# Which engine requests the pages of a block-sparse cache: sample attention of a two-layer decoder step

## The chip, the core and the metric

The kernel runs on one core of a Trainium2 chip. The metric is the device time of one execution in microseconds (us); the times given are medians of several runs. One more execution was profiled, and all views of the trace come from that one.

The engines go by the profile's names: PE is TensorE (PEld its weight loads), DVE is VectorE, ACT is ScalarE, POOL is GpSimd and SP is SyncE. A q behind the name (SPq, POOLq) marks the engine's instruction sequencer, which waits, branches and issues DMAs. L746 is line 746 of the kernel.

## What is computed

One inference step runs through two layers, for a prompt of 256 tokens and for 8 sample sequences of 8 new tokens each. The change touches the sample attention of layer 0 alone. There, 8 heads of mixer A attend to a window of past keys, and 8 heads of mixer B (block-sparse) attend to the best three of eight blocks of 256 past keys, which lie in 128-row pages that a page table names:

```python
page_sums = jnp.sum(pool[:, :, 0].astype(F32), axis=1)
k_mean = page_sums[page_table[:, :nbp * ppb]].reshape(Bd, nbp, ppb, H, hd).sum(axis=2) / MOBA_BLOCK
gate = jnp.einsum('bthe,bnhe->bthn', q.astype(F32), k_mean)
sel, sel_valid = moba_select(gate, qpos // MOBA_BLOCK)
...
kv_sel = pool[phys, :, :, jnp.arange(H)[None, None, :, None, None]]
...
p, _ = softmax_stats(jnp.concatenate([s_sel, s_own], axis=-1), valid)
```

Here `pool` is `cache_moba_kv`, 160 pages of 128 rows with keys and values of 8 heads x 64 (float32), and `page_table` has 16 pages for each of the 8 sequences. The window's cache, `cache_win_kv`, has 2048 rows for each sequence. The kernel reads all 16 pages of each sequence, computes the scores against all of them, and masks the blocks that aren't chosen.

## The kernel before

The program is a row of stages (`phase`), each a block of five instruction streams, with a barrier of all engines behind it. The stage in question is `sample_attention_phase`. It works on the 8 sequences in 4 pairs, one body a pair: the first and the last body are unrolled, the middle two are passes of a loop (`Fori`) that every engine runs for itself.

All cache rows come through one ring, `KV`, of 7 slots with four tiles of 128 rows x 512 float32 each (256 KB a tile). A slot takes one half chunk: four tiles of one sequence of the pair. The keys or values of mixer B for a pair are 16 tiles a sequence, so 8 half chunks of four pages; those of mixer A are 10 tiles a sequence, in 6 half chunks (the last two hold two tiles each, requested in halves of 64 rows). A body requests, in this order: K of mixer B (32 pages), V of mixer A (24 requests), K of mixer A for the next pair (24 requests), V of mixer B (32 pages). The first K of mixer A is requested ahead of the bodies. `load_body` (lines 721 to 732) holds this order, and gives each half chunk its slot and, as `when_free`, the wait until the slot's earlier tiles have been used (`released`, on counts of TensorE's transposes, `k_turned`, and of its products with values, `v_used`).

A page's address is known only from the table. `load_pages` (lines 740 to 746) first loads the page numbers of its tiles from the table `PTAB` in SBUF into registers (line 743), then waits for the slot, then issues a DMA for each page (line 746). It takes `odd`: SyncE calls it with 0 and requests tiles 0 and 2 of a half chunk, GpSimd calls it with 1 and requests tiles 1 and 3. The two streams run the same `load_bodies` beside each other, each with its own waits; only SyncE requests mixer A's tiles (line 773) and the constants (line 779). Tiles of even and odd pages count on different semaphores, `chunk_in[1]` and `chunk_in[2]`, 32 for each half chunk, and `slot_of` (lines 785 to 802) makes TensorE wait for both.

TensorE's order in a body: transpose the K tiles of mixer B (line 833), with the scores a chunk behind (line 814); mixer A's probabilities (line 851) and its products with V (line 860); the same for the K of mixer A of the next pair; mixer B's probabilities and its products with V (line 860); the outputs (line 878). VectorE (line 917) and ScalarE (line 922) copy the transposed keys out of PSUM; VectorE starts on them when the constants are in (`consts_in`, line 1053).

Of the kernel before, what the change touches and what calls it, by code (L numbers as in the profile page):

```python
# [85 lines left out]
def hybrid_step(nc, io, stop=None):  # L86
# [9 lines left out]
    def sem(name):  # L96
        sems.append(nc.alloc_semaphore(name=name))
        return sems[-1]
# [532 lines left out]
    def sample_attention_phase(QS, NATS):  # L631
# [25 lines left out]
        consts_in, table_in, zeroed = sem("consts_in"), sem("table_in"), sem("zeroed")  # L657
# [44 lines left out]
        with nc.Block() as block:  # L702
# [18 lines left out]
            def load_body(eng, load, b, last):  # L721

                for kv, mixer in ((0, 1), (1, 0), (0, 0), (1, 1)):
                    ahead = (kv, mixer) == (0, 0)
                    if last and ahead:
                        continue
                    c0 = FIRST_CHUNK["KV"[kv], mixer] - (START if last and kv == 1 and mixer == 1 else 0)
                    for j in range(len(sizes2[mixer])):
                        n = START + c0 + j

                        load(kv, mixer, (b + 1 if ahead else b) * 2 + j % 2, j // 2, n % SLOTS,
                             lambda b=b, c=c0 + j - SLOTS: released(eng, b, c))

            def load_bodies(eng, load):
                load_body(eng, load, 0, False)
                with eng.Fori(1, NPAIR - 1) as b:
                    load_body(eng, load, b, False)
                load_body(eng, load, NPAIR - 1, True)

            def load_pages(eng, kv, b, chunk, slot, when_free, odd):  # L740

                tiles = range(odd, CHUNKS_B[chunk], 2)
                pages = [eng.value_load(PTAB[0:1, bass.ds(b * NPAGE + 4 * chunk + x, 1)], min_val=0, max_val=NPOOL - 1) for x in tiles]
                when_free()
                for x, page in zip(tiles, pages):
                    eng.dma_start(KV[:, slot, x, :], pool[bass.ds(page, 1), kv].rearrange("o p n -> (o p) n")).then_inc(chunk_in[1 + odd][slot], 16)  # L746

            @block.gpsimd
            def _(gp):
                def load(kv, mixer, b, chunk, slot, when_free):  # L750
                    if mixer == 1:
                        load_pages(gp, kv, b, chunk, slot, when_free, 1)

                gp.wait_ge(table_in, 16)
                load_bodies(gp, load)

            @block.sync
            def _(sp):
                def load(kv, mixer, b, chunk, slot, when_free):
                    if mixer == 1:  # L760
                        load_pages(sp, kv, b, chunk, slot, when_free, 0)
                        return
                    first, n = 4 * chunk, CHUNKS_A[chunk]
                    when_free()
                    parts = 4 // n
                    for t in range(first, first + n):
                        for q in range(parts):
                            rows = P // parts
                            if t < FAR_TILES:
                                src = far[bass.ds(b, 1), kv, t, :, 0:8].rearrange("o m r n -> (o m) r n")  # L770
                            else:
                                src = near[bass.ds(b, 1), kv, t - FAR_TILES, q * rows:(q + 1) * rows].rearrange("o p n -> (o p) n")
                            sp.dma_start(KV[q * rows:(q + 1) * rows, slot, t - first, :], src).then_inc(chunk_in[0][slot], 16)

                sp.dma_start(PTAB[0:1, 0:NB * NPAGE], io["page_table"].rearrange("b n -> (b n)").rearrange("(o n) -> o n", o=1)).then_inc(table_in, 16)
                for j in range(START):
                    load(0, 0, j % 2, j // 2, j, lambda: None)
                for dst, name in ((WB, "win_bias"), (NBIAS, "new_bias"), (HM, "head_mask"), (TSEL, "token_select"), (TIE, "tie")):
                    sp.dma_start(dst[:], io[name]).then_inc(consts_in, 16)
                sp.wait_ge(table_in, 16)  # L780
                load_bodies(sp, load)
# [1817 lines left out]
    def run():  # L2599
        if phase(setup_phase):  # L2600
            return
        with ExitStack() as even:
            stage.append(even)
            QS, NATS = sb("QS", [P, 24, NS]), sb("NATS", [NS, 2048])
            with ExitStack() as prompt:
                stage.append(prompt)
                QKV, NAT = sb("QKV", [P, 24, TOK]), sb("NAT", [P, 3, 2048])
                if phase(norm_and_project, 0, 7, io["w_in_even"], 0, 3 * 2 * W_MIX, 3, copy_to(QKV), True) or done():
                    return
                if phase(kv_rows_phase, QKV, NAT) or phase(prompt_attention_phase, QKV, NAT):  # L2610
                    return
                if phase(keep_samples_phase, QKV, NAT, QS, NATS):
                    return
                stage.pop()
            if phase(sample_attention_phase, QS, NATS):
                return
            stage.pop()
# [157 lines left out]
```

## Time and profile before

| | us |
|---|---|
| median of 3 runs | 2518.68 |
| lowest and highest of them | 2517.49, 2525.24 |
| the profiled execution | 2501.28 |
| its span, from first to last instruction | 2499.8 |
| PE busy in the span | 2122.2 |
| DVE, ACT, POOL busy in the span | 618.8, 366.5, 105.3 |
| SyncE's DMA queue q1: 493.14 MB | 56.2% of 16 engines' span |
| GpSimd's DMA queue q0: 41.43 MB | 4.8% of 16 engines' span |

The page's chain that ended last reaches back only to the last stage, the experts of layer 1, so it says nothing on the stage that the change touches. For that one the views must be asked for its own stretch, from about 250 to 629 us. In them, "busy" leaves out what a sequencer does: SyncE never shows as busy, and its work must be read from its DMA instructions and from its waits.

### The profile page before, as it was taken

Reading aid. Unit: us, or ns where it says so; the run is one execution under the profiler, and the core shown is the slowest. Engines: PE = TensorE matmul, PEld = TensorE weight load, DVE = VectorE, ACT = ScalarE, POOL = GpSimd, SP = SyncE. Lnnn points to the kernel's source line nnn. Section 1 sums busy time; section 2 is a strip of 40 time slices with the busy share of each in tenths; the row PEclk is TensorE's granted clock in tenths of the full one; section 3 lists DMA queues with packets and bytes.
Section 4 is the critical chain, followed back from the end, with each engine's and each line's share of the span. In section 5 each row is a group of like instructions: output and inputs, shape, how many; then the busy total and the mean of one; then the engine's idle time right before and its main releaser. Section 6 shows DMA issues by size and latency. Waiting matters only on the chain. (4 is left out here: it accounts for less than half of the span.)

```text
span 2499.8 us, 53899 instructions
## 1 busy us (share of the span) xinstructions
PE 2122.2 (85%) x23313; PEld 1441.6 (58%) x23313; DVE 618.8 (25%) x1304; ACT 366.5 (15%) x906; POOL 105.3 (4%) x182
## 2 busy tenths in 40 slices
PE   7979498888799998987642895799999999999975
PEld 4745355444477776664432784566686666667643
DVE  2023254343200001032357333221112111111103
ACT  2014132222100001111010110121111011001101
POOL 0000111221000000000100000000000000000001
PEclk9989699899899999977856666899999999999987
DMA  7247799999712313563001003197997879899795
GB/s 260 101 168 285 228 297 313 302 332 299 269 68 101 126 59 101 179 218 120 15 18 26 10 2 88 63 350 303 344 346 270 338 292 373 330 354 383 295 403 180
DMA packets 290386, 538.07 MB, mean 215 GB/s; under 512 B 33077, under 2 KB 83122, under 8 KB 290156
## 3 DMA queue, kind: packets, MB, share of 16 engines
q1 hardware_dynamic: 276982, 493.14, 56.2%
q0 software_dynamic: 12960, 41.43, 4.8%
q8 instruction: 181, 2.97, 0.5%
q14 instruction: 49, 0.40, 0.1%
q10 hardware_dynamic: 214, 0.13, 0.0%
HBM read 520.82 MB, written 13.83 MB: 214 GB/s over the span
## 5 line engine op out<-in xcount | busy, mean ns | idle before, releaser
L2179 PE MATMUL PS<-moe_ring,moe_X 128*32 128x256 f32 (+1 forms) x5376 | 293.2, 368 | 26.3 <-DMA moe_ring<-in_moe_w 19.8
L415 PE MATMUL PS<-H,w_ring 128*128 128x320 f32 (+1 forms) x1008 | 282.8, 444 | 31.1 <-DMA w_ring<-in_w_in_odd 17.6
L2199 PE MATMUL PS<-moe_ring,moe_HT 128*32 128x256 f32 x4224 | 261.6, 381 | 1.6 <-DVE moe_Y L2434 1.3
L415 PEld LDWEIGHTS PS<-H,w_ring 128*128 128x128 f32 (+1 forms) x1008 | 194.7, 194 | 115.7 <-DMA w_ring<-in_w_in_odd 17.9
L2179 PEld LDWEIGHTS PS<-moe_ring,moe_X 128*32 128x32 f32 x5376 | 179.9, 112 | 125.2 <-issue 22.2
L2179 PE MATMUL PS<-moe_ring,H 128*32 128x256 f32 (+1 forms) x3840 | 205.7, 361 | 3.6 <-issue 2.8
L1145 PE MATMUL PS<-H,ffn_ring 128*128 128x320 f32 x704 | 191.7, 436 | 3.5 <-ACT H L240 3.5
L2199 PEld LDWEIGHTS PS<-moe_ring,moe_HT 128*32 128x32 f32 x4224 | 143.9, 111 | 64.8 <-issue 5.1
L833 PE MATMUL PS<-ident,KV 128*128 128x128 f32 x832 | 123.3, 313 | 65.6 <-DVE KTT L917 20.4
L2179 PEld LDWEIGHTS PS<-moe_ring,H 128*32 128x32 f32 x3840 | 131.6, 110 | 66.2 <-issue 4.4
L1145 PEld LDWEIGHTS PS<-H,ffn_ring 128*128 128x128 f32 x704 | 134.8, 192 | 60.1 <-issue 4.9
L833 PEld LDWEIGHTS PS<-ident,KV 128*128 128x128 f32 x832 | 109.6, 162 | 89.2 <-issue 56.5
L2416 DVE TENSOR_TENSOR moe_hid<-moe_silu,PS 128x128 f32<-128x128 f32 x120 | 34.6, 288 | 467.0 <-ACT moe_silu L2316 466.9
L2316 ACT ACTIVATE moe_silu<-PS 128x128 f32<-128x128 f32 (+1 forms) x144 | 38.6, 268 | 658.5 <-PE PS L2179 658.5
L917 DVE COPY KTT<-PS 128x512 f32<-128x512 f32 x104 | 71.9, 692 | 95.1 <-PE PS L833 66.3
L1156 PE MATMUL PS<-ffn_hidden,ffn_ring 128*128 128x320 f32 x352 | 94.9, 432 | 0.0
L746 POOL DMA_DIRECT2D KV<-in_cache_moba_kv x128 | 69.5, 543 | 545.5 <-issue 295.9
L2434 DVE TENSOR_TENSOR moe_Y<-moe_Y,PS 128x256 f32<-128x256 f32 x120 | 50.6, 421 | 154.8 <-PE PS L2199 154.8
L922 ACT ACTIVATE KTT<-PS 128x512 f32<-128x512 f32 x104 | 62.1, 597 | 177.5 <-PE PS L833 177.5
L1156 PEld LDWEIGHTS PS<-ffn_hidden,ffn_ring 128*128 128x128 f32 x352 | 66.9, 190 | 27.9
L1666 PE MATMUL PS<-RH,UU 32*32 32x64 f32 x256 | 25.0, 273 | 50.7 <-DMA UU<-scratch_w 48.5
L2208 PE MATMUL PS<-moe_SL,HN 128*128 128x96 f32 (+3 forms) x336 | 65.8, 328 | 0.0
(451 smaller groups left out, 2098.9 us busy)
## 6 DMA issues: line engine op xcount, KB each, us to landing
moe_ring<-in_moe_w SPq DMA_DIRECT2D x168, 1024.0 KB, 10.4
moe_ring<-in_moe_w SPq DMA_DIRECT2D x40, 2048.0 KB, 15.5
ada_ring<-in_ada_w SPq DMA_DIRECT2D x24, 2048.0 KB, 14.8
KV<-in_cache_win_kv SPq DMA_DIRECT2D x128, 256.0 KB, 8.3
KV<-in_cache_moba_kv POOLq DMA_DIRECT2D x128, 256.0 KB, 6.5
KV<-in_cache_moba_kv SPq DMA_DIRECT2D x128, 256.0 KB, 8.7
ffn_ring<-in_ffn_w SPq DMA_DIRECT2D x14, 2048.0 KB, 13.1
moe_ring<-in_moe_w SPq DMA_DIRECT2D x32, 512.0 KB, 8.5
```

The costliest lines, as they stand in the source:

```text
L415: last = pe.matmul(PS[0:width, banks[g % B], 0:TOK], RING[:, n % R, k, m:m + width], rhs[:, k, :], start=(k == 0), stop=(k == KT - 1))
L746: eng.dma_start(KV[:, slot, x, :], pool[bass.ds(page, 1), kv].rearrange("o p n -> (o p) n")).then_inc(chunk_in[1 + odd][slot], 16)
L833: tr = pe.transpose(PS[:, KBANK[t % 3], i * P:(i + 1) * P], KV[:, slot, x, i * P:(i + 1) * P], ident[:])
L917: copy(KTT[:, chunk % 2, s, :, x * P:(x + 1) * P], PS[:, KBANK[t % 3], :].rearrange("p (i n) -> p i n", n=P)).then_inc(done, 1)
L922: return act.activation(out, in_, ACT.Copy)
L1145: mm = pe.matmul(PS[:, 2 * (f % 2) + w, 0:TOK], RING[:, (n + w) % R, k, m * P:(m + 1) * P], rhs[:, k, :], start=(k == 0), stop=(k == KT - 1))
L1156: mm = pe.matmul(PS[:, 4 + o, 0:TOK], RING[:, n % R, k, o * P:(o + 1) * P], HT[:, k0 + k, :], start=(k0 + k == 0), stop=(k0 + k == FT - 1))
L2179: mm = pe.matmul(PS[32 * j:32 * j + 32, i % 2, 0:2 * w].rearrange("p (a n) -> p a n", a=2), X[:, k, UNIT * u:UNIT * (u + 1)], RING[:, slot ...
L2199: mm = pe.matmul(PS[32 * g:32 * g + 32, 3, 0:256], HT[:, i % 2, 32 * j:32 * j + 32], rows[:, 256 * g:256 * (g + 1)], start=(j == 0), stop= ...
L2208: mm = pe.matmul(PS[:, 4 + k // per, k % per * (512 // per):k % per * (512 // per) + n], HN[0:rows, t, k * P:(k + 1) * P], SL[0:rows, buf, ...
L2316: act.activation(SIL[:, i % 2, 0:w], PS[:, i % 2, 0:w], ACT.Silu).then_inc(silu_done, 1)
L2434: last = dve.tensor_tensor(Y[:, buf, u, :], Y[:, buf, u, :], part, ALU.add)
```

## The change

GpSimd's stream of the stage goes. SyncE requests, for each half chunk of mixer B, tiles 0 and 2 as before, and then tiles 1 and 3, without a second wait for the slot, since it is the same slot. The semaphores and their counts stay, so TensorE's stream is the same.

```diff
-            @block.gpsimd
-            def _(gp):
-                def load(kv, mixer, b, chunk, slot, when_free):
-                    if mixer == 1:
-                        load_pages(gp, kv, b, chunk, slot, when_free, 1)
-
-                gp.wait_ge(table_in, 16)
-                load_bodies(gp, load)
-
             @block.sync
             def _(sp):
                 def load(kv, mixer, b, chunk, slot, when_free):
                     if mixer == 1:
                         load_pages(sp, kv, b, chunk, slot, when_free, 0)
+                        load_pages(sp, kv, b, chunk, slot, lambda: None, 1)
                         return
```

## Rows read from the trace of the kernel before

**Rows 1.** Table by stretches: columns first, then the stage and three parts of it

```profile
core 0: us, PE busy (x) PEld busy (x) DVE busy (x) ACT busy (x) POOL busy (x), PEclk, DMA share, GB/s
250.00:629.00 379.00, 299.64 (x2039) 175.56 (x2035) 151.19 (x239) 99.24 (x203) 69.46 (x128) 0.89 0.95 292
...
473.00:491.00 18.00, 13.10 (x96) 10.75 (x96) 7.88 (x16) 4.78 (x8) 5.76 (x10) 0.72 0.97 337
491.00:527.00 36.00, 31.25 (x211) 18.15 (x202) 20.34 (x30) 10.59 (x22) 1.63 (x4) 0.91 1.06 304
527.00:567.00 40.00, 36.95 (x271) 21.13 (x269) 14.23 (x25) 11.16 (x25) 14.46 (x27) 0.96 1.03 360
```

**Rows 2.** SyncE's waits, 351 to 616 us: total us, times, longest us

```profile
SPq L746 <- PE PS L860: 27.3, 6, 8.1
SPq L773 <- PE PS L833: 3.5, 5, 1.1
SPq L746 <- PE PS L833: 3.5, 2, 2.2
SPq L773 <- PE PS L860: 3.2, 2, 2.0
```

**Rows 3.** SyncE's page instructions, 550.4 to 567.4 us: min/median/max ns, start and end

```profile
L743 SPq FUSED_REGOPS  x15: 152/152/159, 550.5 to 566.1; - x15
...
L743 SPq TENSOR_LOAD <-PTAB x14: 267/268/273, 551.8 to 565.8; - x14
...
L746 SPq DMA_DIRECT2D KV<-in_cache_moba_kv x16: 332/333/660, 550.9 to 567.0; - x16
...
DMA to landing us min/median/max: 4.3/8.0/13.0
```

**Rows 4.** SyncE's DMA instructions in order: start us, length us, requests (xcount)

```profile
254.87 16.37 SPq L773 DMA_DIRECT2D KV<-in_cache_win_kv  x24
...
463.32 0.86 SPq L746 DMA_DIRECT2D KV<-in_cache_moba_kv  x2
...
473.00 17.99 SPq L746 DMA_DIRECT2D KV<-in_cache_moba_kv  x16
...
491.26 35.38 SPq L773 DMA_DIRECT2D KV<-in_cache_win_kv  x48
...
550.89 16.44 SPq L746 DMA_DIRECT2D KV<-in_cache_moba_kv  x16
...
567.38 20.96 SPq L773 DMA_DIRECT2D KV<-in_cache_win_kv  x24
...
614.85 0.86 SPq L746 DMA_DIRECT2D KV<-in_cache_moba_kv  x2
```

**Rows 5.** A pair of GpSimd's requests in the second loop pass: start, length, idle before

```profile
479.56 1.13 POOL L746 DMA_DIRECT2D KV<-in_cache_moba_kv  x2 [1.49 <-issue]
```

**Rows 6.** SyncE's waits, 250 to 351 us

```profile
SPq L746 <- PE PS L833: 19.3, 4, 9.6
SPq L773 <- PE PS L860: 7.4, 2, 7.2
```

**Rows 7.** The start of the stage: GpSimd's first pair of requests, VectorE's first copies

```profile
257.83 1.30 POOL L746 DMA_DIRECT2D KV<-in_cache_moba_kv  x2 [256.35 <-issue]
...
284.61 1.29 DVE L917 COPY KTT<-PS 128x512 f32<-128x512 f32 x2 [28.85 <-DMA TIE<-in_tie]
```

**Rows 8.** TensorE's last work of the stage, in order of time

```profile
622.71 3.65 PE L860 MATMUL PS<-KV,PTB 128*64 128x512 f32 x16 [0.35 <-DMA KV<-in_cache_moba_kv]
627.25 1.04 PE L878 MATMUL PS<-TSEL,ODB 128*128 128x16 f32 x8 [0.88 <-DVE ODB L1036]
```

**Rows 9.** Waits of TensorE's matmuls for DMAs, 351 to 629 us

```profile
PE PS L833 <- DMA KV<-in_cache_win_kv: 7.8, 2, 5.2
...
PE PS L860 <- DMA KV<-in_cache_win_kv: 6.4, 3, 4.3
PE PS L833 <- DMA KV<-in_cache_moba_kv: 6.0, 3, 4.0
```

## Prediction

> **What bounds the kernel now.** The kernel is a row of stages with a barrier of all engines between them, so a stage's own end counts in full. I first took the table by stretches for the sample attention stage, some 250 to 629 us after the start, a 379 us stretch [rows 1]. The reader is to see there that TensorE is busy 299.64 of 379 us and that the DMA share is 0.95: two resources look nearly full, and GpSimd, at 69.46 us, looks idle. DMA also moves more when both queues work: 360 GB/s at 527 to 567, where GpSimd requested 27 pages, against 304 GB/s at 491 to 527, where SyncE requested windows and GpSimd 4 pages [rows 1].
>
> The share of a DMA engine that is taken doesn't say who feeds it, so I went on to SyncE's waits and requests. From 351 to 616 us, while the stage's later tiles are requested, SyncE waited for a free slot for 27.3 + 3.5 + 3.5 + 3.2 = 37.5 us [rows 2]; all the rest of these 264 us it was reading page numbers and issuing. So the SyncE sequencer has 14% to spare, and this is the resource that the change loads.
>
> **What a page costs SyncE.** A page request is a load of the page number (L743: a TENSOR_LOAD of 0.27 us, register work of 0.15 us) and a DMA instruction of 0.333 us [rows 3], with register moves and gaps between them, all in order on one sequencer. The whole is read from stretches without a wait. In the last, unrolled body 16 pages took 16.44 us, counted from the first DMA instruction [rows 4]; the first two loads lie before that, at about 0.55 us each by the parts and their gaps, so (16.44 + 1.1) / 16 = 1.10 us a page. In the loop, where the index is computed from the counter, it is (17.99 + 1.2) / 16 = 1.20 us [rows 4]. GpSimd pays about as much, two pages in 1.13 us of issue after 1.49 us that it waited for nothing shown, 2.62 us [rows 5], so before the change a half chunk of four pages is requested in 2.2 to 2.6 us by two engines. After it, one engine needs 4.4 to 4.8 us. That is 1 MB in 4.8 us, 218 GB/s, below the 304 GB/s that moved with hardly anything but SyncE's queue at work [rows 1]: the pages become bound by their requests.
>
> **Part by part.** (1) GpSimd's 128 page requests go. Nothing in the stage waits for GpSimd but through its pages, so its 69 us of busy time is worth nothing in itself. (2) SyncE gets 128 more loads and requests, queued ahead of the next half chunk's pages and of the window tiles of mixer A, which follow them in its queue; who waits in the end is TensorE, for the slot's semaphores (the sum of both page semaphores' counts is unchanged). Of the 128, 16 belong to the first K pages, 48 to the V pages of the first body and the K and V pages of the last (all unrolled), and 64 to the two loop passes.
>
> The 16 of the first K pages cost 16 x 1.10 = 17.6 us, and I cost them at nothing: ahead of 351 us SyncE waits 19.3 us for slots of page tiles and 7.4 us for values of mixer A to be used [rows 6], and the second wait comes after these pages and ends when TensorE is done, not SyncE. If that cover is gone the end is up to 17.6 us later.
>
> The other 112 come in a stretch in which SyncE has 37.5 us to spare: 48 x 1.10 + 64 x 1.20 = 52.8 + 76.8 = 129.6 us more work. Taken off: the 37.5 us of waits, since SyncE is then behind TensorE and finds its slots free. Also taken off: requests held up by what is queued before them. The last 24 window requests, with GpSimd's pages beside them, took 20.96 us, where the first 24 of the stage took 16.37 us, 4.6 us less [rows 4]. The windows of the two loop passes (35.38 us for 48 in the second [rows 4]) are left as they are. What remains is 129.6 - 37.5 - 4.6 = 87.5 us.
>
> (3) At the start, GpSimd's first four pages (the first two at 257.83) no longer go ahead of the constants; VectorE waits for the last constant, TIE, until 284.61, 28.85 us [rows 7]. Their 1.05 MB at the stage's mean of 292 GB/s [rows 1] is 3.6 us. The value lies between 0 and that; I take 3.6, since VectorE is what holds TensorE there, and the wait of 7.4 us before 351 us [rows 6] ends when TensorE is done, so that SyncE starts the V pages earlier by as much.
>
> (4) The end. Before, the last page was requested by 615.7 us [rows 4] and TensorE's last work of the stage ended at 628.3, 12.6 us later, because TensorE had values of earlier slots left to multiply. After, TensorE waits for the last page: 4.3 us to landing (the shortest of the unrolled K pages [rows 3]), then one chunk of values, 3.65 us, the mask 0.88 and the output 1.04 us [rows 8], together 9.9 us, 2.7 us less.
>
> Sum: 87.5 - 3.6 - 2.7 = 81 us. The profiled execution took 2501.28 us for a span of 2499.8 us, so 2582 us by it; the median of the runs shown is 2518.68 us, 17.4 us above the profiled one, and I add the 81 us to the median: **2600 us**, 3.2% slower.
>
> **Unknown costs.** The second group of two pages of a half chunk has no wait of its own, which saves at most the register work of 0.1 us for each of 56 groups: 0 to 6 us less. At the loop's return SyncE stood from 464.2 to 473.0 us, 8.8 us where two loads need 1.2 [rows 4]; no wait in the rows ended it, and a longer body could make it dearer: 0 to 7.6 us more, and I take 0 more since the one pass shown has it already. TensorE that is starved is granted a lower clock (0.72 at 473 to 491, where it waited for pages, against 0.96 at 527 to 567 [rows 1]); the slower transposes could keep some of SyncE's waits alive. Of 37.5 us I take none and allow a third, 12.5 us, for the upper end. The lower end comes from the page's price: its listed instructions alone sum to 0.27 + 0.15 + 0.33 = 0.75 us; were the gaps half of what I read, 0.95 us a page, the sum is 129.6 - 106.4 = 23 us smaller, +58 us. The upper end is 81 + 12.5 + 7.6 + 3.6 = +105 us.
>
> **A rule against this sum.** The rows say that SyncE issues a 256 KB page in 1.1 to 1.2 us where the DMA engines, at 360 GB/s, move it in 0.73 us [rows 1, 4]. The Trainium skill, page "DMA: Bandwidth & Descriptors", section "Issuing engines are not separate DMA queues", says that requests from several engines run on the same 16 DMA engines and that spreading them saves only the sequencer's time to initiate, "which is usually small relative to the DMA itself". By that rule the change would be about free; the trace disagrees on "small" for this kernel's pages, since each needs a load from memory for its address.
>
> **Rivals.**
> - *The requests are hidden* (no change). The stage is held by the DMA engines and TensorE, both near full [rows 1], and SyncE's pages only need to keep up. Then the stage moves by the start's 3.6 us alone, 2515 us. Against it: SyncE may lose no more than its slack. 37.5 + 4.6 + 3.6 + 2.7 = 48.4 us over 112 pages is 0.43 us a page; above that price the end moves, and the DMA instruction with the load's first part costs 0.6 us.
> - *One order pays* (faster). Now the two queues drift: about the loop's return GpSimd requested pages while SyncE stood until 473.0, and a slot can't be used until both its halves are in. With one queue pages land in the order of use, and TensorE's waits for DMA after 351 us, 7.8 + 6.4 + 6.0 = 20 us [rows 9], would vanish: 2518.7 - 20 - 3.6 = 2495 us. It decides only if a page costs SyncE under 0.43 us, so that it stays ahead; nothing in the rows does.
> - *Half hidden* (slower by less). If loads of page numbers ran under the slot waits that remain, and the loop's return were covered as well, 0.55 us of each of some 60 pages goes, 33 us: 2567 us and less. For it: the first two loads of each half chunk do stand ahead of the wait. Against: with SyncE late there are no waits to run under.
> - *A second loss* (slower by more). TensorE in bursts at the lower clock holds slots, and SyncE waits again; with the cover of the first K pages gone too, 105 + 17.6: 2641 us.
>
> **How the numbers follow.** My case, SyncE's sequencer as the bound with +58 to +105 us, has 0.80; a larger loss 0.05; a smaller one 0.07; no change 0.05; faster 0.03. So slower by over 0.3% 0.92, within 0.3% 0.05, faster 0.03 (0.3% is about what a measurement of this kernel can tell from no change). 0.80 lies within 2577 to 2624; I widen it a little on both sides, to 2568 to 2630, for the part of the neighbours that touches it.
>
> **What would show it.** In the trace of the changed kernel SyncE's waits for slots after 351 us should fall from 37.5 us to a few; its page requests should run 1.1 and 1.2 us apart over 32 and, across V and the next K, 64 pages; TensorE's waits on page DMAs should grow from 6 us to most of 81; a page should land in about 4 us instead of a median of 8 [rows 3]; the DMA share of the stage should fall to about 0.8, and its rate from 292 to 292 x 379 / 460 = 240 GB/s; the constants should land near 281 us. I am wrong if SyncE still waits for slots by tens of us, or if the page's price falls below 0.9 us.

## Result and profile after

The changed kernel takes 2584.24 us (median of 4 runs, 2578.59 to 2591.64), the kernel before 2518.93 us (median of 4, 2517.49 to 2525.24): a ratio of 1.0262, 95% interval 1.0239 to 1.0285. That is 65.3 us more; 81 us were forecast.

A stage's time is taken below from SyncE's request of the page table, its first of the stage, to its first request of the next stage's weights. Before it was 629.52 - 254.51 = 375.0 us, by these two lines of the trace of before:

```profile
254.51 0.31 SPq L775 DMA_DIRECT2D PTAB<-in_page_table  x1
...
629.52 6.22 SPq L363 DMA_DIRECT2D w_ring<-in_w_out_even  x4
```

These are SyncE's DMA instructions after (start, length, requests), in the columns of [rows 4]:

```profile
255.24 0.31 SPq L767 DMA_DIRECT2D PTAB<-in_page_table  x1
...
350.22 74.11 SPq L746 DMA_DIRECT2D KV<-in_cache_moba_kv  x64
424.59 36.59 SPq L765 DMA_DIRECT2D KV<-in_cache_win_kv  x48
462.58 79.05 SPq L746 DMA_DIRECT2D KV<-in_cache_moba_kv  x64
541.89 33.71 SPq L765 DMA_DIRECT2D KV<-in_cache_win_kv  x48
576.99 69.99 SPq L746 DMA_DIRECT2D KV<-in_cache_moba_kv  x64
647.03 14.85 SPq L765 DMA_DIRECT2D KV<-in_cache_win_kv  x24
663.21 34.36 SPq L746 DMA_DIRECT2D KV<-in_cache_moba_kv  x32
710.02 5.87 SPq L363 DMA_DIRECT2D w_ring<-in_w_out_even  x4
```

From 350 us on one request follows the other to the stage's last page, with hardly a hole. The stage takes 710.02 - 255.24 = 454.8 us, 79.8 us more in the two profiled executions. SyncE's waits for slots in it, from 349 to 698 us, against the 37.5 us of [rows 2]:

```profile
SPq L765 <- PE PS L852: 2.4, 1, 2.4
SPq L765 <- PE PS L825: 0.5, 1, 0.5
```

The page DMA instructions of the same stretch (min/median/max ns) and the time from issue to landing (us), against [rows 3]; by their medians the instructions are as long as before, and a page lands in 3.4 us instead of 8.0: at 1.1 to 1.2 us from page to page, some three are on their way at a time:

```profile
L746 SPq DMA_DIRECT2D KV<-in_cache_moba_kv x224: 332/333/1515, 350.2 to 697.2; - x112
...
DMA to landing us min/median/max: 2.5/3.4/11.3
```

The table by stretches, in the columns of [rows 1]: the stage, a stretch of pages and one of windows. The DMA share fell from 0.95 to 0.84 and the rate from 292 to 241 GB/s; where pages are requested, 352 to 425 us, the DMA engines are a quarter free:

```profile
250.70:709.50 458.80, 327.38 (x2039) 185.16 (x2035) 151.02 (x239) 99.30 (x203) 0.00 (x0) 0.84 0.84 241
352.00:425.00 73.00, 53.27 (x346) 30.22 (x345) 20.28 (x35) 15.74 (x32) 0.00 (x0) 0.88 0.75 233
425.00:462.00 37.00, 27.41 (x165) 13.93 (x163) 17.61 (x27) 8.42 (x18) 0.00 (x0) 0.86 1.04 267
```

Those who wait for it now are TensorE's products with V (L852) and its transposes (L825); total us, times, longest:

```profile
PE PS L852 <- DMA KV<-in_cache_moba_kv: 27.6, 8, 5.7
PE PS L825 <- DMA KV<-in_cache_moba_kv: 21.7, 8, 4.5
```

The end of the stage on TensorE (answering [rows 8]) and VectorE's first copy (answering [rows 7]):

```profile
692.28 3.65 PE L852 MATMUL PS<-KV,PTB 128*64 128x512 f32 x16 [1.77 <-DMA KV<-in_cache_moba_kv]
701.36 5.52 PE L852 MATMUL PS<-KV,PTB 128*64 128x512 f32 x16 [5.42 <-DMA KV<-in_cache_moba_kv]
707.78 1.03 PE L870 MATMUL PS<-TSEL,ODB 128*128 128x16 f32 x8 [0.90 <-DVE ODB L1028]
```

```profile
281.86 1.29 DVE L909 COPY KTT<-PS 128x512 f32<-128x512 f32 x2 [25.37 <-DMA TIE<-in_tie]
```

The last chunk's values wait 5.42 us for the last page, and the constants hold VectorE for 25.37 us instead of 28.85. The last values run at a granted clock of 0.65 (a mean of the two levels), those before them, at 692 to 696 us, at 1.00, the higher level:

```profile
701.00:707.00 6.00, 5.52 (x16) 1.68 (x16) 0.06 (x1) 0.00 (x0) 0.00 (x0) 0.65 0.00 0
```

### The profile page after: what moved, and what is told of

Same layout as the page of the kernel before. It is cut to its first block and busy times, and to the rows that moved or that the text cites. A ratio compares the mean times of both kernels' runs of the same rounds, so it can differ in the third digit from the quotient of the medians.

```text
span 2590.0 us, 53859 instructions
## 1 busy us (share of the span) xinstructions
PE 2155.1 (83%) x23313; PEld 1461.0 (56%) x23313; DVE 618.7 (24%) x1304; ACT 366.7 (14%) x906; POOL 36.1 (1%) x53
## 5 line engine op out<-in xcount | busy, mean ns | idle before, releaser
L825 PE MATMUL PS<-ident,KV 128*128 128x128 f32 x832 | 129.0, 321 | 89.0 <-DMA KV<-in_cache_win_kv 22.7
L825 PEld LDWEIGHTS PS<-ident,KV 128*128 128x128 f32 x832 | 114.3, 167 | 113.4 <-issue 88.6
L852 PE MATMUL PS<-KV,PTB 128*64 128x512 f32 x256 | 72.2, 722 | 27.6 <-DMA KV<-in_cache_moba_kv 27.6
L852 PEld LDWEIGHTS PS<-KV,PTB 128*64 128x64 f32 x256 | 22.4, 167 | 78.4 <-issue 78.4
```

The source lines that it names most:

```text
L825: tr = pe.transpose(PS[:, KBANK[t % 3], i * P:(i + 1) * P], KV[:, slot, x, i * P:(i + 1) * P], ident[:])
L852: return pe.matmul(PS[64 * s:64 * s + 64, OBANK, :], PT[m][0:rows, t, s, :], v, start=start, stop=stop)
```

## Experiments

The theory is that the time is SyncE's own: each page costs its sequencer a load, a check and a request, and four of them a half chunk are more than the stage leaves it. The rivals: that one queue, its order or the DMA engines cost the time, or that one order gains some. All results together; ratios are to the kernel before run on the same chip, and "stage" is from the one profiled execution of each. The medians don't all come from one chip; on the four chips the kernel before took 2517.59 to 2522.00 us. "Computed" page numbers leave the page table out, so these two kernels read other pages:

| kernel | pages requested by | page numbers | stage us | median us | ratio (95%) |
|---|---|---|---|---|---|
| before | SyncE, GpSimd | a load each | 375.0, again 386.0 | 2518.93 | 1 |
| after | SyncE | a load each | 454.8, again 451.4 | 2584.24 | 1.0262 (1.0239 to 1.0285) |
| b_idleloads | SyncE, GpSimd | a load each, 4 idle loads on SyncE | 454.9 | 2588.32 | 1.0270 (1.0235 to 1.0305) |
| b_gpsimd_all | GpSimd | a load each | 471.8 | 2603.73, one run | |
| a_four | SyncE | one load for four, checked | 407.3 | 2533.81 | 1.0045 (1.0028 to 1.0062) |
| a_four_nocheck | SyncE | one load for four | 380.2 | 2508.45 | 0.9951 (0.9932 to 0.9970) |
| a_nolookup | SyncE | computed | 373.1 | 2504.65 | 0.9941 (0.9915 to 0.9967) |
| b_keep | SyncE, GpSimd | K: a load each, V: kept | 380.8 | 2514.64 | 0.9986 (0.9967 to 1.0006) |
| b_four | SyncE, GpSimd | one load for four, checked | 387.3 | 2518.65 | 0.9984 (0.9969 to 1.0000) |
| b_four_nocheck | SyncE, GpSimd | one load for four | 380.6 | 2514.27 | 0.9986 (0.9966 to 1.0006) |
| b_nolookup | SyncE, GpSimd | computed | 379.4 | 2514.25 | 0.9986 (0.9971 to 1.0001) |
| a_four_consts | SyncE, constants first | one load for four | 362.7 | 2495.82 | 0.9910 (0.9886 to 0.9934) |

**SyncE's time alone (b_idleloads).** To the kernel before:

```diff
                         load_pages(sp, kv, b, chunk, slot, when_free, 0)
+                        for x in (1, 3, 1, 3):
+                            sp.value_load(PTAB[0:1, bass.ds(b * NPAGE + 4 * chunk + x, 1)], min_val=0, max_val=NPOOL - 1)
                         return
```

> The kernel before, in which GpSimd still requests tiles 1 and 3 of each half chunk, but SyncE loads four more page numbers after its own two requests and uses none of them. SyncE's work for a half chunk is then two requests with their loads and four loads: 2 x 1.2 + 4 x 0.6 = 4.8 us in the loop, as in the changed kernel; DMAs, queues and their order between engines stay as before. If the sequencer's time is what costs (my theory), the stage takes 445 to 465 us instead of 375 and the kernel about 2585 us. If it is the single queue, its order or the DMA engines (rival), nothing is lost: 375 us and 2519 us.

Measured: 454.9 us for the stage and 1.0270, the changed kernel's loss, with no DMA moved. SyncE's DMA instructions of that kernel:

```profile
253.69 0.31 SPq L777 DMA_DIRECT2D PTAB<-in_page_table  x1
...
352.34 72.00 SPq L746 DMA_DIRECT2D KV<-in_cache_moba_kv  x32
...
462.26 77.44 SPq L746 DMA_DIRECT2D KV<-in_cache_moba_kv  x32
...
708.60 4.91 SPq L363 DMA_DIRECT2D w_ring<-in_w_out_even  x4
```

SyncE's 32 pages with 64 idle loads take 72.00 and 77.44 us, where its 64 pages took 74.11 and 79.05 us in the changed kernel. The two queues and GpSimd's half of the pages save nothing. The loss is the sequencer's time.

**The load taken away (a_nolookup).** To the changed kernel:

```diff
-                pages = [eng.value_load(PTAB[0:1, bass.ds(b * NPAGE + 4 * chunk + x, 1)], min_val=0, max_val=NPOOL - 1) for x in tiles]
+                pages = [b * NPAGE + 4 * chunk + x for x in tiles]
```

> The changed kernel, SyncE requesting all pages, but page x of sequence b is taken from pool row 16 b + x, computed from the loop's counter: the page table isn't read for the requests, so the output is that of other pages. All pages still go through one queue in one order, same bytes. By my theory a page's price falls from 1.1 to 1.2 us to about 0.55 us, 112 x 0.6 = 67 us less, and the stage falls from 455 us to 375 to 390 us, 2505 to 2535 us in all. By the rival of the single queue the loss stays: 455 us, 2584 us.

Measured: 373.1 us and 0.9941, 2504.65 us: just under the 375 to 390 us and the 2505 to 2535 us that the theory expected, and below the kernel before. Its SyncE requests, then its table by stretches (pages, then windows):

```profile
255.27 0.32 SPq L767 DMA_DIRECT2D PTAB<-in_page_table  x1
...
348.74 41.87 SPq L746 DMA_DIRECT2D KV<-in_cache_moba_kv  x64
...
628.33 5.96 SPq L363 DMA_DIRECT2D w_ring<-in_w_out_even  x4
```

```profile
352.00:390.00 38.00, 34.19 (x234) 18.66 (x232) 11.89 (x22) 10.32 (x23) 0.00 (x0) 0.96 1.05 375
486.00:524.00 38.00, 32.38 (x231) 17.34 (x223) 21.55 (x32) 11.41 (x23) 0.00 (x0) 0.96 1.06 284
```

64 pages in 41.87 us instead of 74.11, through one queue and in one order, at 375 GB/s. So one queue moves pages as fast as two did (360 GB/s in [rows 1]). These pages lie in a row in the pool, but a_four_nocheck below moves the table's own pages through one queue at 365 GB/s.

**The other sequencer (b_gpsimd_all).** GpSimd calls `load_pages` with 0 and 1 in the kernel before, and SyncE for the windows only:

```diff
-                        load_pages(gp, kv, b, chunk, slot, when_free, 1)
+                        load_pages(gp, kv, b, chunk, slot, when_free, 0)
+                        load_pages(gp, kv, b, chunk, slot, lambda: None, 1)
...
-                        load_pages(sp, kv, b, chunk, slot, when_free, 0)
                         return
```

> The kernel before, but GpSimd requests all pages and SyncE only the windows of mixer A. A page costs GpSimd 2.62 / 2 = 1.31 us, so the 64 pages from one body's V to the next body's K take 84 us; they can't start until the windows' slots are free again, about 25 us after the last K page, so a body lasts some 110 us, as with SyncE alone. By the sequencer theory (one sequencer, whichever, for four loads and four requests) the stage takes 440 to 475 us and the kernel 2575 to 2605 us. If SyncE's queue in particular was what cost, two queues are at work here and the stage is near 380 us.

Measured: 727.38 - 255.60 = 471.8 us, 2603.73 us. Three of GpSimd's requests (start, length, idle before):

```profile
403.40 1.13 POOL L746 DMA_DIRECT2D KV<-in_cache_moba_kv  x2 [1.43 <-issue]
405.86 1.13 POOL L746 DMA_DIRECT2D KV<-in_cache_moba_kv  x2 [1.33 <-issue]
...
461.94 1.13 POOL L746 DMA_DIRECT2D KV<-in_cache_moba_kv  x2 [29.64 <-PE PS L860]
```

Two pages in 2.46 to 2.56 us, 1.2 to 1.3 us a page. One sequencer for all pages loses, whichever it is. That the windows are on another engine doesn't make up for it: between two bursts of pages GpSimd waits, here 29.64 us, until TensorE's products with V (L860) have freed a slot of the ring, which pages and windows fill in turn.

**Cheaper loads in one queue (a_four, a_four_nocheck).** Four page numbers lie side by side in the table, and one instruction can fill four registers. To the changed kernel, with the second call of `load_pages` taken out, so that tiles 0 to 3 are requested in turn, each counted on the semaphore that it had:

```diff
-                tiles = range(odd, CHUNKS_B[chunk], 2)
-                pages = [eng.value_load(...) for x in tiles]
+                tiles = range(CHUNKS_B[chunk])
+                row = PTAB[0:1, bass.ds(b * NPAGE + 4 * chunk, 4)]
+                pages = nc.values_load_multi_w_load_instructions(row, [eng.engine], min_val=0, max_val=NPOOL - 1)[1]
```

> The changed kernel, SyncE requesting all pages in one order, but the four page numbers of a half chunk, which stand side by side in the table, are loaded by one instruction into four registers. By the sequencer theory a half chunk costs SyncE one load of 0.3 to 0.5 us, four checks of about 0.17 us and four requests of 0.53 us, some 3.3 us instead of 4.4 to 4.8: over the 56 half chunks from the first V pages on that is 60 to 80 us less, so the stage comes out at 375 to 395 us and the kernel at 2500 to 2525 us. If one order of the pages is itself worth something (a rival that gave a faster kernel before), it is below the kernel before by up to 0.6%; if not, it is level with it or above.

Measured: 407.3 us and 1.0045, above the expected 375 to 395 us. Two half chunks of its page numbers, 555 to 562 us (min/median/max ns):

```profile
L744 SPq FUSED_REGOPS  x8: 147/150/152, 556.4 to 560.7; - x8
L744 SPq SEQ_ASSERT  x8: 18/18/18, 556.6 to 560.9; - x8
L744 SPq TENSOR_LOAD <-PTAB x2: 302/302/303, 556.0 to 559.6; - x2
```

The load of four takes 0.30 us, hardly more than a load of one. But the bounds checks remain, one for each number, and with their gaps they take 0.26 us, not the 0.17 us that was expected. 64 pages take 58.02 us, with the first load and checks (58.02 + 1.3) / 64 = 0.93 us each, still too much. Without the checks (`skip_runtime_bounds_check_because` in the call):

> As the kernel with one queue and one load for a half chunk's four page numbers, without the instructions that check each number's bounds, which took 0.26 us a page there (register work 0.15 us, an assertion 0.02 us, gaps). SyncE's half chunk falls from 3.4 to 3.6 us to 2.4 to 2.6 us, about what two engines needed together in the kernel before. Sequencer theory: 56 x 1.04 = 58 us come off SyncE's stream, which was 20 to 30 us too long there, so SyncE waits for slots again and the stage lands where the kernel with computed page numbers was, 373 to 380 us, 2503 to 2512 us in all: a kernel with one queue that beats the kernel before. If the loss had another source than the sequencer's time, it stays near the 407 us and 2534 us of the kernel with checks.

Measured: 633.52 - 253.37 = 380.2 us, 2508.45 us, 0.9951. SyncE waits for slots again, from 351 to 625 us:

```profile
SPq L747 <- PE PS L852: 18.7, 6, 4.7
SPq L765 <- PE PS L852: 9.3, 4, 3.5
SPq L765 <- PE PS L825: 0.9, 2, 0.7
```

The table's pages now come as fast as those of a_nolookup (a stretch of pages, in the columns of [rows 1]):

```profile
348.00:390.00 42.00, 37.24 (x282) 20.97 (x282) 15.18 (x27) 12.35 (x27) 0.00 (x0) 1.00 1.05 365
```

So with one queue the stage goes down with the page's price, from 454.8 over 407.3 to 380.2 and 373.1 us, until SyncE waits again. What holds it from there, TensorE or the DMA engines (busy 0.98 of this stage) or their start, wasn't separated. This kernel requests all pages from SyncE, as the change does, and is 0.5% faster than the kernel before.

**Was the kernel before bound by requests? (b_keep, b_four).** In the first, each body's page numbers are kept for V:

```diff
+                if kv == 0:
+                    kept[j, odd] = [eng.value_load(...) for x in tiles]
+                pages = kept[j, odd]
```

> The kernel before, but both engines keep a body's page numbers in registers from the K pages to the V pages, so that the V requests need no load: a V page costs 0.55 instead of 1.1 to 1.2 us on either engine. By my theory SyncE was 86% taken before, so a part of the 64 x 0.6 = 38 us that it saves shows: its waits grow, and the stage, now held by TensorE and the DMA engines, gains 5 to 15 us (2504 to 2514 us). If SyncE's requests did not hold the kernel before at all, it stays at 2519 us.

> The kernel before, with the requests split between SyncE and GpSimd as it had them, but each engine loads all four page numbers of a half chunk by one instruction and uses its two. SyncE's price for a half chunk falls from 2.2 to 2.4 us to about 2.0 us. By the sequencer theory alone that is worth little, since the kernel with page numbers kept in registers gained only 0.1%: 2510 to 2522 us. If one order pays, the kernel with one queue and the same load is faster than this one by some 10 us.

Measured: 0.9986 and 0.9984, both intervals reaching 1.0000 or past it. b_keep's 2514.64 us lies just above the 5 to 15 us gain that I expected (2504 to 2514 us). In b_keep SyncE's waits from 351 to 622 us grew to 42.7 + 16.9 + 4.1 + 3.0 = 66.7 us: most of what it saved, it waited. Making requests cheaper is worth 0.1 to 0.2%, by the intervals less than 0.4%, once two sequencers share them, so requests hardly held the kernel before.

**Is one order worth something? (b_four_nocheck, b_nolookup).** The partners of a_four_nocheck and a_nolookup, with the requests split as before and the same loads or none.

> The same load without checks, but the pages split between SyncE and GpSimd as in the kernel before; SyncE then has more than 60 us of waits. It asks what one order is worth once the requests are cheap on both sides. If nothing, it equals or beats the kernel with one queue and the same load, 2500 to 2510 us. If one order is worth the 10 to 15 us by which the kernel with computed page numbers beat the one that keeps its numbers in registers, this one stays at 2512 to 2520 us.

> The kernel before, SyncE and GpSimd sharing the pages, but page x of sequence b is taken from pool row 16 b + x, computed from the loop's counter, so the page table isn't read for the requests and the output is that of other pages. It is the partner of the kernel with one queue and computed page numbers, which came to 0.9941 of the kernel before (0.9915 to 0.9967). If one order of the pages is worth time in itself, this one stays at 0.998 to 1.000 of the kernel before, like the others with split requests (0.9984 to 0.9986). If cheap requests were the whole gain there, or the rows of the pool in a row, it comes to 0.992 to 0.996 as well.

Measured: 0.9986 and 0.9986, where the kernels with one queue came to 0.9951 and 0.9941. For the computed page numbers the intervals are apart (0.9971 to 1.0001 and 0.9915 to 0.9967); for the load of four they just aren't, but those two kernels ran on one chip, and there the means of their runs (8 and 12) differ by 7.5 us, with a 95% interval of 3.2 to 11.8. So at an equal, low price one queue is some 0.4%, 6 to 10 us, faster. The profiles show a part: VectorE's first copies wait 30.80 us for the constants in b_nolookup and 25.90 us in a_nolookup (first b_nolookup, then a_nolookup):

```profile
288.63 1.29 DVE L917 COPY KTT<-PS 128x512 f32<-128x512 f32 x2 [30.80 <-DMA TIE<-in_tie]
```

```profile
282.42 1.29 DVE L909 COPY KTT<-PS 128x512 f32<-128x512 f32 x2 [25.90 <-DMA TIE<-in_tie]
```

That is 4.9 of the 6.4 us between their stages (379.42 and 373.06 us). Whether the rest is the order in which pages land stays open: the stages of a_four_nocheck and b_four_nocheck differ by 0.4 us only, although the same 3.4 us of the start should be in them.

**The constants first (a_four_consts).** In a_four_nocheck, the constants' five requests are moved ahead of the loop over the first window keys:

```diff
+                for dst, name in ((WB, "win_bias"), ...):
+                    sp.dma_start(dst[:], io[name]).then_inc(consts_in, 16)
                 for j in range(START):
                     load(0, 0, j % 2, j // 2, j, lambda: None)
-                for dst, name in ((WB, "win_bias"), ...):
-                    sp.dma_start(dst[:], io[name]).then_inc(consts_in, 16)
```

> The kernel with one queue, one load and no checks, in which SyncE requests the stage's constants ahead of the first window keys instead of behind them. In the profiles VectorE's first copies wait for the last constant for 25 to 29 us of the stage, with 5.2 MB of keys ahead of it; taking 1 MB of pages away from ahead of them moved their landing by about 3.6 us. If what is queued ahead of the constants holds the start, the first copy starts some 12 us earlier or more, and the stage gains 5 to 12 us on the kernel without this step. If the keys themselves are the bound at the start, it gains nothing.

Measured: 617.04 - 254.32 = 362.7 us, 2495.82 us, 0.9910, the fastest kernel of the study: against a_four_nocheck 17.5 us less for the stage in the profiles and 12.6 us less by the medians, a little more than the 5 to 12 us expected. VectorE's first copy now waits 11.15 us, for TensorE:

```profile
266.73 0.69 DVE L909 COPY KTT<-PS 128x512 f32<-128x512 f32 x1 [11.15 <-PE PS L825]
```

**Both kernels once more (b_again, a_again).**

> The kernel before, unchanged, profiled once more. It asks where the 17 us between the first profiled execution (2501 us) and the median of the timed runs (2519 us) lie. If they lie in the sample attention stage (375.0 us from barrier to barrier in the first profile), that stage should now take about 390 us, and the stage's change of +80 us in the two profiles is too large by as much. If they lie in other stages, the stage takes 375 +- 3 us again and the other stages differ by 10 to 20 us in sum.

> The changed kernel, unchanged, profiled once more. The kernel before took 375.0 and 386.0 us for the stage in two profiles. If the changed one's stage is set by SyncE's instructions alone, which take the same time in every execution, it repeats 454.8 us within 2 us, and the kernel's other stages carry what differs between its executions.

Measured: the kernel before took 639.51 - 253.52 = 386.0 us for the stage, 11.0 us more than in the first profile and near the 390 us that would put all 17 us here; the changed one 451.4 us, 3.4 us less (2 us were expected). The rest of the span is 2124.8 and 2125.0 us in the two profiles of before, 2135.2 and 2131.8 us in those of after. SyncE's waits, 351 to 622 us, in the second profile of the kernel before:

```profile
SPq L746 <- PE PS L860: 31.9, 5, 10.2
SPq L773 <- PE PS L860: 7.2, 3, 3.8
SPq L746 <- PE PS L833: 3.5, 3, 2.3
SPq L773 <- PE PS L833: 2.1, 4, 0.6
```

That is 44.7 us of slack instead of 37.5. In two profiles each the stage moved more before (11.0 us) than after (3.4 us). That fits a stage that SyncE's instruction stream sets after the change and no one stream sets before it; what made the 11.0 us isn't shown.

## Why the prediction was right, point by point

- *SyncE's slack decides.* Right. Its waits after 351 us went from 37.5 to 2.9 us, and idle loads alone bring the whole loss.
- *A page's price.* 1.10 us unrolled and 1.20 us in the loop were forecast. The last 32 pages took 34.36 us, with the first two loads (34.36 + 1.1) / 32 = 1.11. The first 64, half of them unrolled, come to (74.11 + 1.1) / 64 = 1.18 where the mean forecast is 1.15; the 64 in which the loop returns to 1.25 with that return in it; the third 64 to 1.11.
- *The loop's return.* The trace of before has 7.6 us over two loads there. After, the request of 498.25 us ends at 498.6 and the next begins at 504.1 us: 5.5 us, 4.3 over two loads. So it was not dearer with a longer body, but cheaper.
- *The stretch of the other 112 pages.* From V's first page to the last page SyncE's stream took 697.57 - 350.22 = 347.4 us instead of 615.71 - 352.68 = 263.0: 84.3 us more, where 87.5 were forecast. The windows in it gave back more than the 4.6 us taken off: the last 24 took 14.85 us instead of 20.96, 6.1 less, and the two groups of 48, left as they were, 36.59 and 33.71 instead of 37.82 and 35.38.
- *The cover of the first 16 pages.* Right: V's first page was requested at 350.22 us, 95.0 us after the stage's first request; before it was 352.68 - 254.51 = 98.2 us, with 16 fewer pages on SyncE.
- *The start.* 3.6 us forecast. VectorE's first copy began 281.86 - 255.24 = 26.6 us into the stage instead of 284.61 - 254.51 = 30.1: 3.5 us.
- *The end.* 9.9 us from the last request to TensorE's last work forecast; it took 707.78 + 1.03 - 697.57 = 11.2 us. The last values took 5.52 us, not 3.65, at a granted clock of 0.65 instead of 1.00; the forecast had taken their time from before.
- *The sum.* +81 us forecast for the profiled pair's stage, 79.8 us measured there. The medians moved by 65.3 us. The step that is off is the one that took the slack and the stage of a single execution for the median's: in the second profile of before the stage was 11 us longer and SyncE had 7.2 us more to spare, while the changed kernel's stage moved by 3.4 us. Against that second profile the changed kernel's two stages are 65.4 and 68.8 us longer, near what the medians moved. Part of that nearness can be luck: the rest of the span was 7 to 10 us longer too in the profiles of after, though over all profiles, with pages on one engine or two, it took 2124.8 to 2135.2 us. I added 81 us to a median that was 17.4 us above the profiled execution, and should have asked first where those 17.4 us lay. 11 us of it lie in this stage in the one further profile; the stages of the unprofiled runs weren't seen.
- *What would show it.* TensorE's waits for page DMAs did grow, from 6 (7 with the smallest row) to 49 us, but not to "most of 81". Of the 79.8 us, 27.7 are slower work: with its clock down from 0.89 to 0.84 TensorE was busy 327.38 us instead of 299.64 for the same instructions. The other 52 us are idle time of TensorE, some 42 of them these waits. A page landed in 3.4 us (about 4 forecast), the rate was 241 GB/s (240), the DMA share 0.84 (0.8).
- *The rivals.* "The requests are hidden" fell with b_idleloads. "One order pays" is true of the time, by 6 to 10 us where pages are cheap to request, and was outweighed as forecast. Its mechanism isn't shown: 3.4 to 4.9 us of it can be the earlier constants, which the sum had, and that pages landing in the order of use pay wasn't seen. "Half hidden" and "a second loss" weren't needed.
- *The rule.* The trace disagreed on "small". The prediction put that down to the load of the address; a_four shows that the bounds check (0.26 us) costs about as much as the load (0.27 us). Both sides of the rule are to be seen: at 1.1 to 1.2 us a page one queue loses 2.6%; at the lower price of a_nolookup and a_four_nocheck it moves pages at 375 and 365 GB/s and loses nothing. The Trainium skill, page "DMA: Bandwidth & Descriptors", section "Rules for kernel authors", says that spreading DMAs over engines doesn't help bandwidth and only saves issue time. The trace agrees with both halves: one queue moved 365 to 375 GB/s in pages, two 360, and the loss came back with idle loads alone (1.0270).
- *A misreading.* I took 360 against 304 GB/s in [rows 1] as two queues against one. It was pages against windows: through one queue a_nolookup moves 375 GB/s in pages and 284 GB/s in windows. The sum didn't rest on it, since 218 GB/s of requests is below both.

## What to carry to other kernels

Price a dynamic DMA by what its sequencer does for it, load, check and issue, and set the sequencer's own waits against it: a sequencer shows as idle in the busy times, and its slack is the sum of its waits. Test it by adding idle instructions to that engine: if they cost what the change cost, no queue is to blame. Where the price is the problem, lower it (one load for neighbouring numbers, no checks where the values are known) before spreading the requests over engines, and take the base of such a sum from more than one execution.

## What the runs showed of the hardware

A load of four neighbouring numbers into registers took 0.302 us, a load of one 0.268 us; each bounds check, with its gaps, 0.26 us, as much as a load. The address of a dynamic DMA (a DMA whose source is known only when the kernel runs) was about half of its request: 64 pages took 74.11 us with loaded and checked numbers and 41.87 us with computed ones, 7.0 us of the latter being waits for slots. A single hardware queue moved 2 KB rows at 375 GB/s with a DMA share of 1.05, no less than two queues did; the window tiles came at 267 to 284 GB/s through the same queue, and what makes them slower wasn't tried.
